# Expert weights in 16 KB runs and five places, stored guest results, and two engines copying the down sums

## The chip, the cores and the metric

The kernel runs on one core of a Trainium2 chip. The metric is the device time of one execution in microseconds; the kernel before has a median of 2391.82 us over 3 runs (2386.54 to 2393.46). All data are float32.

## The reference, cut to what matters

The input is 256 tokens of width 1024. A first block (a mixer and a mixture of 32 experts, 4 chosen for each token) is followed by a second block of two layers, which also has 256 context tokens. The part that the change touches is the mixture of experts, and the projection of the context tokens with `w_in_2` of the second block's first layer.

```
def moe_ffn(h, router_w, router_b, w_mlp1, b_mlp1, w_mlp2, b_mlp2):
    ...
    top_vals, top_idx = lax.top_k(logits, TOP_K)
    top_w = jax.nn.softmax(top_vals, axis=-1)
    combine = jnp.einsum('tk,tke->et', top_w, jax.nn.one_hot(top_idx, N_EXPERTS, dtype=jnp.float32))
    def expert_step(acc, params):
        w1, b1, w2, b2, gate_e = params
        u = xt @ w1 + b1
        glu = jnp.minimum(u[:, ::2], SWIGLU_LIMIT)
        lin = jnp.clip(u[:, 1::2], -SWIGLU_LIMIT, SWIGLU_LIMIT)
        a = glu * jax.nn.sigmoid(SWIGLU_ALPHA * glu) * (lin + 1)
        out = a @ w2 + b2
        return acc + gate_e[:, None] * out.astype(jnp.float32), None
```

An expert has a first matrix of 1024 x 2048 (8.4 MB) and a second of 1024 x 1024 (4.2 MB); the 32 experts together have 403 MB, and all of it is read once.

## The kernel before

**The expert stage** (`mixture`, from some 250 to 1240 us of the span) works on pairs of experts, one pair a *round*, with 128 gathered token places for the pair. There are 15 rounds written out (`ROUNDS`) and a loop for those that the routing adds; in the profiled execution the loop runs once, so there are 16 rounds. A round has 12 *steps*: eight up steps (`up`, L2219, the first matrices) and four down steps (`down`, L2231, the second). Each step uses 1 MB of weights of each of the two experts. Between step 7 and step 8 PE gathers the next pair's tokens (L2170), turns the hidden values (L2179) and adds biases (L2184); in steps 2 and 4 it adds the last round's output back (L2240). After step 11 the two banks of down sums are copied to `moe_y` by ScalarE, one after the other (L2383). The next round's first biases (`early_biases`) wait for both copies, as they write the same two banks.

**Weights.** SyncE issues the loads (`moe_load`, L1883): 1 MB each, 128 partitions x 8 KB. A place in SBUF holds one of them, and there are eight places: four in `moe_ring`, four in `ring`, the buffer of four slots that the other stages use. For the first round there are four places more, two of them in `b_tok_c`. `halves_done` counts steps; the loads of a step are issued when the step four before it has been computed:

```
sp.wait_ge(halves_done.sem, i * steps + (LEAD + step - 3))
for j in (2 * step, 2 * step + 1):
    self.moe_load(sp, j, experts_of[j % 2], i)
```

PE waits for a step's two pieces before the step (`step_landed`). Twelve pieces are loaded ahead of the stage.

**The guest.** Into the 15 rounds the projection of the context tokens is woven (`guest_projection`): 41 chunks of `w_in_2` pass through a room in `moe_ring`, are split into a high and a low part by ScalarE (L1802) and VectorE (L1829) and multiplied (L1852). Which turn comes next is set by `alternate`, which spreads 45 guest turns over 210 turns of the rounds on each engine. Its results stay in SBUF: in `b_tok_c` (128 x 2 x 2048) and in the second halves of `gq`, `gk`, `gg` and `lr`.

**The hand-over.** When all but the last two steps are done, SyncE refills the four slots of `ring` with the next weights (`refill`, L432). In the second block's first layer (`project`) one DMA within SBUF copies `b_tok_c` into the layer's token tile (`kept`, L561). ScalarE makes the high parts of the slots (L539), VectorE the low parts (L548), and PE multiplies (L770). VectorE's norms of the context tokens (L2994) are the first to read what `kept` copied.

Of the kernel before, what the change touches and what calls it, by code (L numbers as in the profile page):

```python
# [56 lines left out]
MOE_PLACES, MOE_EXTRA, LEAD = 8, 4, 6  # L57
# [165 lines left out]
class Builder:  # L223
# [42 lines left out]
    def allocate(self):  # L266
        nc = self.nc
        self.banks = self.ctx.enter_context(nc.psum_tensor("banks", [P, 8, 512], F32))
# [4 lines left out]
        self.n_loaded = 0  # L273
        self.sums_ready = self.counter("sums_ready")
# [464 lines left out]
    def project(self, layout, width, tok, feat, clear=None, constants=None, head=None, norms=None, bufs=None, opened=0, kept=None):  # L739
# [3 lines left out]
        chunks, kept_at = len(layout), self.n_loaded + 16  # L743
# [8 lines left out]
        with ExitStack() as ctx, self.stage() as block:  # L752
# [80 lines left out]
            def _(dve):  # L833
# [3 lines left out]
                if norms:  # L837
                    asking, l, here = norms
                    flat = self.h[:, 0, :].rearrange("p (h d) -> p h d", d=HD)
                    turns = self.norms_vector(dve, tok, flat, self.cond[:, 0:4, 0:8], asking, l, here, kept_at)  # L840
# [267 lines left out]
    def attention(self, heads, units, side):  # L1108
# [7 lines left out]
        with ExitStack() as ctx, self.stage() as block:  # L1116
# [21 lines left out]
            @block.sync  # L1138
            def _(sp):
                self.refill(sp, SLOTS)  # L1140
                for j in range(2):
                    self.moe_load(sp, j, j % 2, 0)
                self.refill(sp, len(side["chunks"]) - SLOTS)
# [245 lines left out]
    def first_block(self):  # L1389
        nc = self.nc  # L1390
        self.held, self.held_tok = ExitStack(), ExitStack()
        with ExitStack() as moe, ExitStack() as first:
            bufs = self.split_buffers("pr", 2, first, "right")
            self.opening("b_ada", "norm1_g", bufs)
            self.moe_landed = [self.counter(f"moe_landed{i}").sem for i in range(MOE_PLACES + MOE_EXTRA)]
# [3 lines left out]
            self.norm_out_project(lambda sp: [self.moe_load(sp, j, j % 2, 0) for j in range(2, 6)])  # L1399
# [286 lines left out]
    def hold_tokens(self):  # L1686

        hold = lambda name, shape: self.sb(name, shape, ctx=self.held, side="right")
        gq, gk = (hold(f"b2_{n}0", [P, 2 * S]) for n in ("gq", "gk"))
        gg, lr = hold("b2_gg0", [P, 2, 2 * S]), hold("b2_lr0", [32, 2 * S])  # L1690
        return self.sb("b2_tok_c", [P, 2, TOKW], ctx=self.held_tok, side="right"), gq, gk, gg, lr

    def experts(self):
# [3 lines left out]
        with ExitStack() as ctx:  # L1697
# [14 lines left out]
            self.tokens = self.hold_tokens()  # L1712
            self.first_place = self.sb("moe_first_place", [P, 2, 2], ctx=ctx)
            self.rms_modulate("norm2_g", 3, 4, lambda sp: [self.moe_load(sp, j, j % 2, 0) for j in (6, 7)])
            self.mixture(self.route(comb, comb_t, b2, ctx), comb_t, b2, ctx)

    def guest_projection(self, halves_done):
# [5 lines left out]
        tok_c, gq, gk, gg, lr = self.tokens  # L1723
        feat = [gq[:, S:2 * S], gk[:, S:2 * S], gg[:, 0, S:2 * S], gg[:, 1, S:2 * S], lr[:, S:2 * S]]
        spare = self.moe_more[2][:, :, :].rearrange("p a (b c) -> p (a b) c", c=SPAN)
        raw = spare[:, 0:GUEST_SLOTS, :]
        his, los = (self.over(f"guest_{part}", [P, 2, SPAN], self.moe_more[2], 4 * SPAN * (GUEST_SLOTS + 2 * b), F32R)
# [33 lines left out]
        needed, copies, last = [], 0, {4: 0, 5: 0}  # L1761
        for x in range(n):
            needed.append(max(last[b] for b in outs(x)))
            if ends[x]:
                for b in outs(x):
                    copies += 1
                    last[b] = copies

        def sync(sp):
            for turn in range(n + 4):  # L1770
                if turn == 0:
                    sp.wait_ge(halves_done.sem, LEAD + 3)
                if turn < n:
# [4 lines left out]
                    for c0, width in columns:  # L1778
                        sp.dma_start(dst[:, :, at:at + width], w[:, k:k + kn, c0:c0 + width])\
                            .then_inc(landed[turn % GUEST_SLOTS], 16)  # L1780
                        at += width
                yield

        def scalar(act):
            for turn in range(n + 4):
# [19 lines left out]
                if 0 <= x < n and ends[x]:  # L1805
                    kind, i, *_ = plan[x]
                    act.wait_ge(sums.sem, sums.at(x + 1))
                    for t, b in enumerate(outs(x)):
                        if kind == "tok":
                            op = nc.scalar.copy(tok_c[:, t, SPAN * i:SPAN * i + SPAN], self.bank[b][:, :])  # L1810
                        else:
                            op = nc.scalar.copy(feat[i], self.bank[b][0:plan[x][4], 0:S])
# [3 lines left out]
        def vector(dve):  # L1816
            for turn in range(n + 4):
# [16 lines left out]
        def tensor(pe):  # L1834
            for turn in range(n + 4):
# [23 lines left out]
        return dict(turns=n + 4, sync=sync, scalar=scalar, vector=vector, tensor=tensor)  # L1859
# [1836 lines left out]
```

## Time and profile before

| what | value |
|---|---|
| median of 3 runs | 2391.82 us |
| the profiled execution | 2393.04 us |
| its span, first to last instruction | 2391.3 us |
| PE busy over the span | 2260.6 us, 95% |
| DMA moved over the span | 619.29 MB, 259 GB/s on average |
| expert weights, loads of 1024 KB | 382 recorded in the trace |

An engine's busy time is a share of the whole span; stages have different limits, so the DMA share is read by slice: slices 6 to 20 of 40 stand at nine tenths or more and move 412 to 420 GB/s, those from the 22nd on, after the expert stage, 78 to 190. A row of the waits names the engine that waited, what released it, the total, the number of waits and the longest. A DMA row counts packets: here one packet is one contiguous run, and each DMA adds 16 short ones (under 512 B) that signal its end.

### The profile page before, as it was taken

The page shows a single profiled execution, that of the slowest core. Times are in us where ns is not written, and L with a number is a line of the kernel's source. Part 1 is how long each engine was busy: PE and PEld are TensorE (multiplying, and loading weights), DVE is VectorE, ACT ScalarE, POOL GpSimd, SP SyncE. Part 2 cuts the span into 40 slices and gives each one's busy share as a digit, 9 for nine tenths or more (in the row PEclk, how much of TensorE's full clock was granted, in tenths as well). Part 3 has the DMA queues.
Part 4 walks back from the last instruction along what each step waited for, and adds up shares of the span by engine and source line. Part 5 has one row for each costly group of instructions (what it writes and reads, how often), then busy time and mean ns, then how long its engine had stood idle before and what let it go on. Part 6 is the DMA issues. An engine that isn't in the chain of part 4 may idle for free. (4 is left out here: it accounts for less than half of the span.)

```text
span 2391.3 us, 32696 instructions
## 1 busy us (share of the span) xinstructions
PE 2260.6 (95%) x13332; PEld 1425.4 (60%) x13332; DVE 961.1 (40%) x1734; ACT 661.7 (28%) x1062; POOL 117.1 (5%) x136
## 2 busy tenths in 40 slices
PE   7999999999999999999989988999999999989998
PEld 4866443334344444444447554678888878458997
DVE  3455322221122122221236665644344454656664
ACT  3343211110111111111034554342121253454333
POOL 0200000000000000000000041200000100111001
PEclk9999999999999999999999999999999999999999
DMA  9577799999999999999995444232332324445652
GB/s 347 159 290 271 293 414 417 420 419 420 415 413 412 420 418 419 419 419 418 420 359 190 141 142 151 78 89 79 106 106 78 107 79 146 156 145 142 177 180 84
DMA packets 238644, 619.29 MB, mean 259 GB/s; under 512 B 13696, under 2 KB 165248, under 8 KB 180000
## 3 DMA queue, kind: packets, MB, share of 16 engines
q1 hardware_dynamic: 238496, 617.21, 68.6%
q8 instruction: 106, 1.74, 0.3%
q14 instruction: 42, 0.34, 0.0%
HBM read 614.01 MB, written 1.05 MB: 257 GB/s over the span
## 5 line engine op out<-in xcount | busy, mean ns | idle before, releaser
L2219 PE MATMUL banks<-moe_ring,moe_x 128*64 128x512 f32 (+1 forms) x1296 | 233.7, 595 | 12.8 <-DMA moe_ring<-in_w_mlp 12.8
L2859 PE MATMUL banks<-ff_xhi,ff_whi 128*128 128x512 f32 (+1 forms) x704 | 238.7, 339 | 7.1 <-DVE ff_xlo L2755 6.4
L2859 PE MATMUL banks<-ff_xhi,ff_wlo 128*128 128x512 f32 (+1 forms) x704 | 237.6, 338 | 0.0
L2859 PE MATMUL banks<-ff_xlo,ff_whi 128*128 128x512 f32 (+1 forms) x704 | 237.5, 337 | 0.0
L2219 PE MATMUL banks<-ring,moe_x 128*64 128x512 f32 (+1 forms) x1248 | 219.8, 595 | 0.2 <-DMA ring<-in_w_mlp 0.2
L548 DVE TENSOR_TENSOR ff_wlo<-ring,ff_whi 128x2048 fp32r<-128x2048 f32 (+2 forms) x72 | 152.1, 2112 | 97.3 <-ACT ff_whi L539 94.9
L2463 DVE SCALAR_TENSOR_TENSOR res<-banks,mod,res 128x256 f32<-128x256 f32 x136 | 59.6, 480 | 276.8 <-PE banks L2240 266.6
L2219 PEld LDWEIGHTS banks<-moe_ring,moe_x 128*64 128x64 f32 (+1 forms) x1296 | 71.7, 126 | 156.9 <-issue 155.7
L539 ACT CAST ff_whi<-ring 128x2048 fp32r<-128x2048 f32 (+2 forms) x72 | 126.8, 1761 | 124.8 <-PE banks L2891 118.3
L2219 PEld LDWEIGHTS banks<-ring,moe_x 128*64 128x64 f32 (+1 forms) x1248 | 66.8, 126 | 142.3 <-issue 142.2
L2859 PEld LDWEIGHTS banks<-ff_xhi,ff_whi 128*128 128x128 f32 x704 | 134.3, 191 | 24.0 <-DVE ff_xlo L2755 6.2
L2859 PEld LDWEIGHTS banks<-ff_xlo,ff_whi 128*128 128x128 f32 x704 | 134.3, 191 | 13.9
L2859 PEld LDWEIGHTS banks<-ff_xhi,ff_wlo 128*128 128x128 f32 x704 | 134.3, 191 | 13.9
L1829 DVE TENSOR_TENSOR guest_wlo<-moe_ring,guest_whi 128x512 fp32r<-128x512 f32 (+1 forms) x41 | 28.0, 684 | 282.1 <-ACT guest_whi L1802 282.1
L2891 PE MATMUL banks<-ff_hid_hi,ff_whi 128*128 128x512 f32 (+1 forms) x352 | 119.2, 339 | 0.4 <-DVE ff_wlo L548 0.3
L2891 PE MATMUL banks<-ff_hid_lo,ff_whi 128*128 128x512 f32 (+1 forms) x352 | 118.3, 336 | 0.0
L2891 PE MATMUL banks<-ff_hid_hi,ff_wlo 128*128 128x512 f32 (+1 forms) x352 | 118.3, 336 | 0.0
L2231 PE MATMUL banks<-ring,moe_hid 128*64 128x512 f32 (+1 forms) x640 | 116.8, 597 | 0.0
L2231 PE MATMUL banks<-moe_ring,moe_hid 128*64 128x512 f32 (+1 forms) x640 | 113.2, 594 | 0.0
L1802 ACT CAST guest_whi<-moe_ring 128x512 fp32r<-128x512 f32 (+1 forms) x41 | 25.1, 613 | 311.5 <-DMA moe_ring<-in_w_in 311.5
L548 DVE TENSOR_TENSOR pr_wlo<-ring,pr_whi 128x2048 fp32r<-128x2048 f32 (+1 forms) x34 | 75.8, 2229 | 84.2 <-ACT pr_whi L539 84.2
L770 PE MATMUL banks<-pr_whi,pr_xhi 128*128 128x512 f32 (+3 forms) x272 | 101.3, 372 | 6.9 <-DVE pr_xlo L2755 5.2
(479 smaller groups left out, 3750.1 us busy)
## 6 DMA issues: line engine op xcount, KB each, us to landing
moe_ring<-in_w_mlp SPq DMA_DIRECT2D x194, 1024.0 KB, 12.6
ring<-in_w_mlp SPq DMA_DIRECT2D x188, 1024.0 KB, 11.3
ring<-in_w_ada SPq DMA_DIRECT2D x64, 1024.0 KB, 5.0
ring<-in_w_ffn_in SPq DMA_DIRECT2D x88, 512.0 KB, 5.1
ring<-in_w_in SPq DMA_DIRECT2D x60, 512.0 KB, 4.9
ring<-in_w_out SPq DMA_DIRECT2D x24, 512.0 KB, 4.6
ring<-in_w_ffn_out SPq DMA_DIRECT2D x32, 384.0 KB, 3.2
front<-in_w_ada SPq DMA_DIRECT2D x8, 1024.0 KB, 15.3
```

Source lines behind the costliest of these rows:

```text
L539: self.nc.scalar.copy(self.piece(bufs[0], x % depth, kn, width), src)\
L548: self.nc.vector.tensor_tensor(self.piece(bufs[1], x % depth, kn, width), src, self.piece(bufs[0], x % depth, kn, width).bitcast(F32), ALU ...
L770: mm = nc.tensor.matmul(target(g, out), a, b, start=(k == 0 and term == 0), stop=(k == KC - 1 and term == 2))
L1802: nc.scalar.copy(buffer(his[:, x % 2, :], x), buffer(raw[:, x % GUEST_SLOTS, :], x))\
L1829: nc.vector.tensor_tensor(buffer(los[:, x % 2, :], x), buffer(raw[:, x % GUEST_SLOTS, :], x), buffer(his[:, x % 2, :], x).bitcast(F32), AL ...
L2219: mm = nc.tensor.matmul(u_bank[o][c:c + n_cols, :], x[:, kk, c:c + n_cols], piece(i, 2 * kk + m)[:, 512 * o:512 * o + 512], start=False, s ...
L2231: mm = nc.tensor.matmul(y_bank[o][c:c + n_cols, :], hid[:, 2 * part + r, c:c + n_cols], piece(i, 2 * (ups + part) + m)[:, at:at + 512], st ...
L2463: return nc.vector.scalar_tensor_tensor(r, source, self.mod[:, 5, d, 0:1], r, ALU.mult, ALU.add)
L2859: mm = nc.tensor.matmul(bank[:, 0:width], w[:, k, :], xp[:, k, :], start=(k == 0 and term == 0), stop=(k == KC - 1 and term == 2))
L2891: mm = nc.tensor.matmul(self.bank[d][:, 0:width], w[:, k - k0, :], hp[:, k, :], start=(k == 0 and term == 0), stop=(k == fp - 1 and term = ...
```

## The change

Each expert load becomes 2 MB: 128 partitions x 16 KB, two rows of a first matrix or four of a second, so that one piece serves one expert for two steps. There are five places of 2 MB (three in `moe_ring`, two in `ring`), and a sixth for the first round, which the guest then uses as its room. Six pieces are loaded ahead, the same bytes as before. PE waits for pieces ahead of every even step, and SyncE issues two pieces whenever an even count of steps is done. The added loop (the 16th round) uses four of the places. The guest's results go from PSUM to a small buffer and from there to DRAM in nine DMAs; the second block's first layer reads them back in six. Of the two banks of down sums ScalarE copies the first and VectorE the second. The refill for the second block waits for all steps, where before it waited for all but two. `LEAD`, an offset in the step count, goes; `n_pairs` holds the pairs beyond the written-out rounds.

```diff
-MOE_PLACES, MOE_EXTRA, LEAD = 8, 4, 6
+MOE_PLACES, MOE_FIRST, MOE_PIECES = 5, 6, 12
...
+        self.dram["kept_tok"] = nc.dram_tensor("kept_tok", (P, 2, TOKW), F32, kind="Internal").ap()
+        self.dram["kept_feat"] = nc.dram_tensor("kept_feat", (P, 5, S), F32, kind="Internal").ap()
...
-            self.tokens = self.hold_tokens()
+            self.guest_room = self.sb("guest_room", [P, 2, KC * CW], ctx=ctx)
+            self.guest_out = self.sb("guest_out", [P, 2, 2, SPAN], ctx=ctx)
...
+                x = turn - 5
+                if x in taken_at:
+                    kind, i, *_ = plan[x]
+                    sp.wait_ge(taken.sem, taken.at(taken_at[x]))
+                    src = out[:, nth[x] % 2, :, :]
+                    if kind == "tok":
+                        dst = self.dram["kept_tok"][:, :, SPAN * i:SPAN * i + SPAN]
+                    else:
+                        src, dst = src[0:plan[x][4], 0, 0:S], self.dram["kept_feat"][0:plan[x][4], i, :]
+                    sp.dma_start(dst, src).then_inc(kept.sem, 16)
...
     def moe_spot(self, i, j):
-        if isinstance(i, int) and i == 0 and j < MOE_PLACES:
-            return (j if j < MOE_PLACES // 2 else MOE_PLACES // 2 + j), 16
-        return (j + 4) % MOE_PLACES, i * 48 + 16 * ((j + 4) // MOE_PLACES)
+        if not isinstance(i, int):
+            place = (MOE_PLACES - 1, 0, 1, 2)[j % 4]
+            before = len([g for g in range(MOE_PIECES * ROUNDS) if self.moe_spot(g // MOE_PIECES, g % MOE_PIECES)[0] == place])
+            return place, (i - ROUNDS) * 48 + 16 * (before + j // 4 + 1)
+        g = MOE_PIECES * i + j
+        if g < MOE_FIRST:
+            return (0, 1, 2, MOE_PLACES, 3, 4)[g], 16
+        return (g - MOE_FIRST) % MOE_PLACES, 16 * ((g - MOE_FIRST) // MOE_PLACES + 2)
+
+    def moe_next(self, g):
+        return {0: 6, 1: 7, 2: 8, 3: None, 4: 9, 5: 10}.get(g, g + MOE_PLACES)
...
     def moe_load(self, sp, j, expert, i):
-        if j < 2 * KC:
-            w = self.dram["w_mlp1"][0].rearrange("e (c p r) n -> e c r p n", p=P, r=2)[own, j // 4, j // 2 % 2, :, :]
+        if j < KC:
+            w = self.dram["w_mlp1"][0].rearrange("e (c p r) n -> e c p (r n)", p=P, r=2)[own, j // 2, :, :]
         else:
-            w = self.dram["w_mlp2"][0].rearrange("e (c p r s) n -> e c r p (s n)", p=P, r=2, s=2)[own, (j - 16) // 4, j // 2 % 2, :, :]
+            w = self.dram["w_mlp2"][0].rearrange("e (c p r) n -> e c p (r n)", p=P, r=4)[own, (j - KC) // 2, :, :]
...
                 def up(i, tiles, kk):
-                    step_landed(i, kk)
+                    if kk % 2 == 0:
+                        step_landed(i, kk // 2)
...
                 def down(i, tiles, part):
-                    step_landed(i, ups + part)
+                    if part % 2 == 0:
+                        step_landed(i, (ups + part) // 2)
...
-                    for c in range(2):
-                        nc.scalar.copy(y[:, 512 * c:512 * c + 512], y_bank[c][:, :]).then_inc(y_taken.sem, 1)
+                    nc.scalar.copy(y[:, 0:512], y_bank[0][:, :]).then_inc(y_taken.sem, 1)
...
+                    dve.wait_ge(halves_done.sem, i * steps + steps)
+                    nc.vector.tensor_copy(y[:, 512:D], y_bank[1][:, :]).then_inc(y_taken.sem, 1)
...
                 def rounds():
                     own = {0: range(FIXED)}
-                    for i in range(ROUNDS):
-                        for turn in range(TURNS):
-                            if turn in STEP_TURNS:
-                                nth = i * steps + STEP_TURNS.index(turn)
-                                if nth < 2:
-                                    first_step(nth + 6)
-                                at, step = (nth + 4) // steps, (nth + 4) % steps
...
+                    for nth in range(ROUNDS * TURNS):
+                        if nth % TURNS in STEP_TURNS:
+                            done = nth // TURNS * steps + STEP_TURNS.index(nth % TURNS) + 1
+                            if done % 2 == 0:
+                                sp.wait_ge(halves_done.sem, done)
+                                for g in (self.moe_next(done - 2), self.moe_next(done - 1)):
+                                    if g and g < MOE_PIECES * ROUNDS:
...
+                                        self.moe_load(sp, j, own[at][j % 2], at)
...
-                with sp.Fori(ROUNDS, n) as i:
-                    e = [expert_of(sp, i * 2 + m) for m in range(2)]
-                    for step in range(steps):
-                        load_step(i, step, e)
-                sp.wait_ge(halves_done.sem, n * steps + (LEAD - 2))
+                with sp.Fori(0, n) as i:
+                    e = [expert_of(sp, (i + ROUNDS) * 2 + m) for m in range(2)]
+                    for j in range(MOE_PIECES):
+                        sp.wait_ge(halves_done.sem, (i + ROUNDS) * steps + (j - 4 + 2 if j >= 4 else j - 2) // 2 * 2)
+                        self.moe_load(sp, j, e[j % 2], i + ROUNDS)
+                sp.wait_ge(self.guest_kept.sem, self.guest_kept.at(9 * 16))
+                sp.wait_ge(halves_done.sem, (n + ROUNDS) * steps)
                 self.issue_end = len(self.plan)
                 self.refill(sp, SLOTS)
...
                 def kept(sp):
                     if context_out:
-                        self.load(sp, tok[:, 2:4, :], tok_c[:, :, :])
+                        sp.dma_start(tok[:, 2:4, :], self.dram["kept_tok"][:, :, :]).then_inc(self.kept_landed, 16)
+                        for f in range(5):
+                            dst = feat[f][:, S:2 * S]
+                            sp.dma_start(dst, self.dram["kept_feat"][0:dst.shape[0], f, :]).then_inc(self.kept_landed, 16)
```

## Rows read from the trace of the kernel before

**Rows 1.** Page: mean busy share of the 16 DMA engines in 40 slices, tenths.

```profile
DMA  9577799999999999999995444232332324445652
```

**Rows 2.** Waits of PE, 290 to 1230 us: total us, times, longest us.

```profile
PE banks L2184 <- ACT moe_y L2383: 17.7, 15, 1.2
PE banks L2219 <- DMA moe_ring<-in_w_mlp: 12.8, 14, 1.9
```

**Rows 3.** DMA view, 290 to 1235 us: packets, MB; queue with share of 16 engines.

```profile
DMA packets 67037, 393.08 MB, mean 416 GB/s; under 512 B 7784, under 2 KB 17526, under 8 KB 20614
q1 hardware_dynamic: 66978, 392.26, 101.0%
```

**Rows 4.** DMA view, windows of 15 us starting at 284, 764, 1199.

```profile
DMA packets 1215, 6.03 MB, mean 402 GB/s; under 512 B 128, under 2 KB 512, under 8 KB 512
DMA packets 1534, 6.09 MB, mean 406 GB/s; under 512 B 803, under 2 KB 803, under 8 KB 803
DMA packets 865, 6.32 MB, mean 421 GB/s; under 512 B 95, under 2 KB 95, under 8 KB 95
```

**Rows 5.** DMA view, windows of 60 us starting at 700 and at 1130.

```profile
DMA packets 4897, 24.93 MB, mean 415 GB/s; under 512 B 416, under 2 KB 1952, under 8 KB 1952
DMA packets 3455, 25.18 MB, mean 420 GB/s; under 512 B 383, under 2 KB 383, under 8 KB 383
```

**Rows 6.** Timeline of PE, one round: start us, us, instructions, idle before.

```profile
1119.10 7.09 PE L2219 MATMUL banks<-ring,moe_x 128*64 128x512 f32 x32
1126.12 0.50 PE L1852 MATMUL banks<-guest_whi,guest_xhi 128*128 128x512 f32 x1
1127.63 1.89 PE L2240 MATMUL banks<-moe_back,moe_y 128*128 128x256 f32 x8
1149.38 3.65 PE L2219 MATMUL banks<-moe_ring,moe_x 128*64 128x512 f32 x16 [0.47 <-DMA moe_ring<-in_w_mlp]
1152.96 4.04 PE L2170 MATMUL banks<-moe_sel,moe_turned_h 128*128 128x128 f32 x32
1167.33 7.04 PE L2231 MATMUL banks<-moe_ring,moe_hid 128*64 128x512 f32 x32
```

**Rows 7.** Groups by line: count, busy us, mean ns, idle before.

```profile
L2383 ACT COPY moe_y<-banks 128x512 f32<-128x512 f32 x32 | 17.2, 589 | 170.2 <-PE banks L2231 170.2
L905 DVE COPY b_qk<-banks 128x512 f32<-128x512 f32 x4 | 2.8, 692 | 0.8 <-PE banks L881 0.8
```

**Rows 8.** Windows: engines' busy us, PEclk, DMA share, GB/s; then SP's DMA issues.

```profile
248.00:252.00 4.00, 4.00 (x24) 2.19 (x24) 0.09 (x1) 0.74 (x2) 0.00 (x0) 1.00 0.01 6
252.00:256.00 4.00, 4.00 (x30) 2.32 (x26) 0.00 (x0) 0.00 (x0) 0.00 (x0) 1.00 0.24 49
268.00:272.00 4.00, 4.00 (x20) 2.03 (x18) 1.75 (x4) 0.62 (x1) 0.00 (x0) 1.00 0.01 4
254.08 6.40 SPq L1883 DMA_DIRECT2D moe_ring<-in_w_mlp  x4
274.12 4.24 SPq L1883 DMA_DIRECT2D ring<-in_w_mlp  x4
```

**Rows 9.** End of the expert stage: SP's issue, a 2 us window, ACT, DVE.

```profile
1227.23 7.34 SPq L432 DMA_DIRECT2D ring<-in_w_in  x10
1230.00:1232.00 2.00, 2.00 (x12) 0.72 (x10) 0.00 (x0) 0.00 (x0) 0.00 (x0) 1.00 1.11 339
1234.11 1.07 ACT L2383 COPY moe_y<-banks 128x512 f32<-128x512 f32 x2 [10.09 <-PE banks L2231]
1240.71 1.90 ACT L539 CAST pr_whi<-ring 128x2048 fp32r<-128x2048 f32 x1 [4.23 <-PEq L252]
1246.05 1.91 ACT L539 CAST pr_whi<-ring 128x2048 fp32r<-128x2048 f32 x1
1262.59 1.91 ACT L539 CAST pr_whi<-ring 128x2048 fp32r<-128x2048 f32 x1 [3.40 <-PE banks L770]
1272.35 0.65 DVE L2994 TENSOR_TENSOR h<-b_tok 128x512 f32<-128x512 f32 x1
```

More of the change, by code:

```diff
@@ L1140, in _ @@
                 self.refill(sp, SLOTS)
-                for j in range(2):
-                    self.moe_load(sp, j, j % 2, 0)
+                self.moe_load(sp, 0, 0, 0)
                 self.refill(sp, len(side["chunks"]) - SLOTS)
@@ L1760, in guest_projection @@
         outs = lambda x: [4, 5] if plan[x][0] == "tok" else [4 + plan[x][1] % 2]
-        needed, copies, last = [], 0, {4: 0, 5: 0}
+        needed, copies, last, taken_at = [], 0, {4: 0, 5: 0}, {}
         for x in range(n):
@@ L1767, in guest_projection @@
                     last[b] = copies
+                taken_at[x] = copies
+        nth = {x: m for m, x in enumerate(taken_at)}
         def sync(sp):
-            for turn in range(n + 4):
+            for turn in range(n + 6):
                 if turn == 0:
-                    sp.wait_ge(halves_done.sem, LEAD + 3)
+                    sp.wait_ge(halves_done.sem, 4)
                 if turn < n:
@@ L1816, in vector @@
         def vector(dve):
-            for turn in range(n + 4):
+            for turn in range(n + 6):
                 if turn == 0:
@@ L1834, in tensor @@
         def tensor(pe):
-            for turn in range(n + 4):
+            for turn in range(n + 6):
                 x = turn - 2
@@ L2327, in _ @@
                 n = trips(pe)
-                with pe.Fori(ROUNDS, n) as i:
-                    for _ in pair(i, even):
-                        pass
-                put_first(n)
-                put_second(n)
+                with pe.Fori(0, n) as i:
+                    for _ in pair(i + ROUNDS, even):
+                        pass
+                put_first(n + ROUNDS)
+                put_second(n + ROUNDS)
             @block.scalar
@@ L2392, in _ @@
                 n = trips(act)
-                with act.Fori(ROUNDS, n) as i:
-                    for _ in pair(i):
+                with act.Fori(0, n) as i:
+                    for _ in pair(i + ROUNDS):
                         pass
@@ L2511, in _ @@
                 n = trips(dve)
[L2512 to L2513 removed]
+                with dve.Fori(0, n) as i:
+                    for _ in pair(i + ROUNDS, even, even):
                         pass
                 for d0 in range(0, KC, 2):
[L2516 removed]
+                    add_put(n + ROUNDS, d0)
             @block.sync
             def _(sp):
[L2520 to L2524 removed]
```

117 lines of the change are left out of this document (48 added, 69 removed).

## The prediction

> **What bounds the kernel now.** Read the page's DMA slices first: from the sixth to the 21st digit, the expert stage, the queue is busy all the time [rows 1]. The DMA view of 290 to 1235 us says the same in one number, a share of 101.0% [rows 3]: there is no gap in which another byte could be moved. Then read PE's waits for that stage [rows 2]. PE stands still for only 30.5 us out of 940: 17.7 us in 15 waits for the copies of the down sums, 12.8 us in 14 waits for weights. So two limits lie within a few per cent of each other. The queue's is the longer one, since it has no gap and PE has. What the change does to the time is what it does to the microseconds of the queue between about 275 us, where its last gap ends, and the end of the stage, plus what it adds between the last transfer and the last step.
>
> **What a packet costs.** I took the DMA view in 62 windows of 15 us from 284 us on; the first, the one with most packets and the last stand in [rows 4]. In each of them 16 engines had 15 us, 240 engine-us. A least-squares line through all 62, 240 us = a x packets + b x bytes, gives a = 10.9 ns for a packet and b = 36.55 ns for 1000 bytes. The middle row tests it: 1534 x 10.9 ns + 6.09 MB x 36.55 = 16.7 + 222.6 = 239.3 us; the last one gives 9.4 + 231.0 = 240.4. By thirds of the stage a is 12.1, 10.7 and 9.0 ns. The two windows of 60 us [rows 5] alone give less: 1442 more packets go with 0.25 MB less, at 960 us / 25.18 MB that is 9.5 us, 6.6 ns for each.
>
> **The change part by part.**
>
> *16 KB runs.* Two loads of 1 MB are 256 data packets and 32 that signal the end (the pure window has 383 of those in 3455, one in nine); one load of 2 MB is 128 and 16. 144 packets fewer are 144 x 10.9 ns = 1.57 engine-us, 0.098 us over 16 engines. By 275 us the weights of eight steps, 16.8 MB, have been moved; the other 386 MB are 184 loads of 2 MB: 184 x 0.098 = **18.0 us** less. In GB/s that is 420 before and 428 after. Lower bound 0 (no 16 KB packet stands in this trace, and its cost may be that of two of 8 KB), with [rows 5] 11, upper bound 20 with 12.1 ns. I take 18, from the fit over the whole stage.
>
> A second, weaker witness: the Trainium skill (DMA: Bandwidth & Descriptors, section on the iDMA fabric) lists 408.7 GB/s for a load stream of 4 KB rows alone on its HBM stack. An estimate from that page and the 419.7 GB/s of 8 KB packets here would put 16 KB at 425, worth 12 us, and the sum below at about 2 us slower than before. No run here shows 4 KB rows.
>
> *Guest results through DRAM.* Four stores of 512 KB in 2 KB runs, four of 128 KB and one of 32 KB in 1 KB runs are 2.65 MB in 1712 packets with their ends. At a and b: 18.7 + 97.0 = 115.7 engine-us, **+7.2 us** in a queue without gaps. Bounds 0 (where PE is the later one, the queue has room) and 14 (a write to DRAM at twice a read; the stretch shows none). Reading them back falls in a stage where the queue is half idle, below.
>
> *Pieces for two steps.* Now step 7 waits for its own 2 MB, as the 0.47 us at 1149.38 in [rows 6]. After, steps 6 and 7 wait together for 4 MB, so the same bytes are needed one step earlier. A step is 3.51 us (1119.10 to 1126.12 for two). Inside the stage this costs nothing as long as the queue goes on, because the period is the queue's; at the last round it stays: **+3.5 us**, bounds 0 and 3.5.
>
> *Five places.* From the landing of the pieces for steps 6 and 7, five places are 10.49 MB, 24.4 us of queue. The places of steps 8 and 9 come free after 7.0 us for two steps and 14.4 us from the gathering to the end of step 9 (1152.96 to 1167.33), 21.4 us, with 1.5 us more for each guest turn between (1126.12 to 1127.63), and the first byte comes 1.0 us behind an issue: SP issues at 254.08, and the 0.24 of the 4 us to 256 are busy [rows 8]. That is 22.4, 23.9 or 25.4 us with no, one or two guest turns; only with two the queue runs dry, for 1 us, and guest turns come every 4.7 turns. **+1 us** over the stage, bounds 0 and 6.
>
> *The 16th round* has four places, two pairs in turn. A pair's transfer is 9.8 us; its successor in the same place is issued when PE has done its two steps (7.0, 8.9 with an added-back half), 1 us before it moves. Most pairs fit; behind the gathering the next one comes 21.4 + 1.0 us after the landing, where two pairs last 19.6. **+2.5 us**, bounds 0 and 6.
>
> *Two engines copy.* ScalarE's copies take 0.589 us each, one after the other; a copy of the same shape from PSUM takes VectorE 0.692 us [rows 7]. PE's wait goes from 1.18 to about 0.8 us. Behind VectorE's new wait stand only its guest halves, which wait for ScalarE anyway. While the queue sets the period, only the last round gives this back: **-0.4 us**; bound -6.2, if PE set all 16.
>
> *The start.* Before, the queue has two gaps, 247.5 to 255 and 267 to 275 us [rows 8], between the pieces loaded ahead and the first places free. After, it waits for the second step (259.6 us) and then for the sixth (277.3), with three pieces, 14.7 us, between: gaps of 13 and 3 us for 16 before. **0**, bounds -2 and +2.
>
> *The hand-over.* The refill is issued behind the last step (1234.1) and not at 1227.23 [rows 9]. It moves 339 GB/s, so the first slot of 1 MB lands after 1.0 + 3.1 us and some tail, about 1239; ScalarE takes it up at 1240.71, held by the stage's end. The second lands 3 us later and is taken at 1246.05. Six reads of 2.65 MB (8 us) follow where one copy of 2 MB did; the fifth slot then lands near 1257 and is wanted at 1262.59, VectorE reads the kept tokens at 1272.35. **0**; without this cover up to 7.
>
> The sum is -18.0 + 7.2 + 3.5 + 1 + 2.5 - 0.4 = -4.2 us. PE can follow: it has 12.8 us of waits for weights to give. From the profiled execution's 2393.04 us that is 2388.8; the median of the runs lies 1.2 us below the profiled one, so I predict **2387.6 us**.
>
> **The rivals.**
>
> *Long packets pay less than the fit says* (slower). The fit's slope comes from windows with the guest's short runs; if their price is their own, 16 KB saves little. For it: the 6.6 ns of [rows 5], and that a falls from third to third of the stage. Against: fitted apart over the same 62 windows, a run under 2 KB takes 31 ns, one of 2 KB 85 and one of 8 KB 310, and 10.9 + 36.55 for each 1000 bytes gives 85.8 and 310.3 for the last two. Its price is the gain alone: 1.65 us for each ns, costs of 13.8 stay. Below 4 ns the kernel is slower by over 7 us. With 0 to 4 ns: 2398 to 2405 us. The Trainium skill (DMA: Bandwidth & Descriptors, why small descriptors are slow) gives some three bus cycles for each packet; as an estimate 3 in 259 for 8 KB, worth about 6 us here, and the sum would be 8 us slower. The 10.9 ns of the fit don't agree with it.
>
> *The coarse pieces cost nothing and PE gains too* (faster). 10.5 MB of places against 8.4 may carry the queue and PE past each other's peaks; then 3.5, 1 and 2.5 fall away, and PE's shorter waits count in half of the rounds: -18 + 7.2 - 3 = -13.8, 2378 us. For it: PE's wait for weights is under 1.9 us each [rows 2]. Against: PE must have twice as much landed at once.
>
> *The hand-over shows.* If the first slots and the read-back come late, 7 us are added: 2394.6, no change. Against it: the 1.7 us and more of cover above.
>
> **How the numbers follow.** The forecast, 2381 to 2394, has 0.47; the faster rival 0.25; the slower one 0.18; the hand-over 0.10. A difference under 0.3% (7.2 us) can't be told from none: faster means below 2384.6, slower above 2399.0. Faster takes the second rival and 0.06 of the forecast's edge, slower 0.15 of the first rival and 0.01 of the others; 0.53 is left for no change. The range reaches into both outer rivals, 2377 to 2402.
>
> **What would show it.** Half as many loads, of 2048 KB, and 427 to 429 GB/s in windows without guest chunks; at 420 the first rival holds. PE's waits for weights fewer but longer, ahead of even steps, in total about 20 us; waits at L2184 near 0.8 us each; a last round some 3 us longer than now; the refill some 7 us after its old place, with ScalarE's first cast still behind the stage's end. The prediction is wrong if the rate stays, if the queue shows gaps after 290 us, or if PE waits for weights in the second block's first layer.

## The result: 1.6% slower, and the profile after

The kernel after takes 2427.7 us, median of 4 runs (2424.59 to 2432.79); the kernel before, run beside it, 2391.0. The ratio is 1.0158, 95% interval 1.0133 to 1.0182. The prediction was 2387.6 us, so it missed by 40 us and on the wrong side, above its range of 2377 to 2402. The profiled execution took 2429.36 us, its span 2427.3.

The page of the kernel after, slices of DMA and the loads of the experts' weights (engine, tile, count, KB each, us to landing):

```profile
DMA  9587799999999999999778534232332324445652
DMA packets 213328, 622.46 MB, mean 256 GB/s; under 512 B 10848, under 2 KB 163488, under 8 KB 179264
moe_ring<-in_w_mlp SPq DMA_DIRECT2D x117, 2048.0 KB, 12.9
ring<-in_w_mlp SPq DMA_DIRECT2D x74, 2048.0 KB, 12.7
```

The loads are half as many and twice as large, as meant. Slices 20 and 21 no longer stand at nine tenths [rows 1]. What PE waited for between 290 and 1280 us (total us, times, longest us):

```profile
PE banks L2238 <- DMA moe_ring<-in_w_mlp: 34.7, 16, 12.5
PE banks L2238 <- DMA ring<-in_w_mlp: 12.1, 10, 2.7
PE banks L2202 <- DVE moe_y L2522: 8.9, 11, 0.9
```

The waits for weights grew from 12.8 us, longest 1.9 [rows 2], to 46.8, longest 12.5. The waits for the copied sums halved. Next, the same 870 us of both kernels in one row each, before first (window, length, busy us of PE, PEld, DVE, ACT and POOL, granted clock, DMA share, GB/s):

```profile
300.00:1170.00 870.00, 843.34 (x4702) 359.51 (x4702) 185.94 (x515) 103.45 (x234) 0.00 (x0) 1.00 1.02 418
```

```profile
300.00:1170.00 870.00, 829.99 (x4610) 359.65 (x4608) 189.71 (x513) 90.93 (x209) 0.00 (x0) 0.99 0.99 413
```

The queue that had no gap has some now, and moves 413 GB/s although its packets are longer. Windows of after show the full rate, a dry queue and a fallen clock apart:

```profile
569.00:584.00 15.00, 15.00 (x69) 6.55 (x66) 2.35 (x5) 0.62 (x1) 0.00 (x0) 1.00 1.01 429
744.00:748.00 4.00, 4.00 (x20) 1.30 (x19) 0.18 (x1) 0.00 (x0) 0.00 (x0) 1.00 0.49 137
1190.00:1194.00 4.00, 4.00 (x22) 1.29 (x18) 0.00 (x0) 0.00 (x0) 0.00 (x0) 1.00 0.00 0
1202.00:1206.00 4.00, 0.00 (x0) 0.00 (x0) 0.00 (x0) 0.00 (x0) 0.00 (x0) 0.53 0.98 418
```

Where the queue is full it moves 429 GB/s. At 744 us it is half empty; from 1186 to 1196 it stands still; then PE stands still. The copies of the down sums, which end a round, begin at 1174.4 (15th) and 1234.1 us (16th) before, and at 1194.5 and 1272.9 after. The rows, the 15th of before first (its 16th stands in [rows 9]), then both of after:

```profile
1174.41 1.07 ACT L2383 COPY moe_y<-banks 128x512 f32<-128x512 f32 x2 [10.09 <-PE banks L2231]
```

```profile
1194.52 0.58 ACT L2402 COPY moe_y<-banks 128x512 f32<-128x512 f32 x1 [10.09 <-PE banks L2251]
1272.89 0.58 ACT L2402 COPY moe_y<-banks 128x512 f32<-128x512 f32 x1 [10.09 <-PE banks L2251]
```

So 20.1 us were lost in 15 rounds and 18.7 in the 16th alone. What lies behind the stage, from the last copy to the end of the span, is 1157.2 us before and 1154.4 after.

**One round, followed.** Timeline of PE in after (start us, us, instructions, idle before), and SyncE's next issue:

```profile
721.21 1.09 PE L2238 MATMUL banks<-ring,moe_x 128*64 128x512 f32 x1 [2.80 <-DMA moe_ring<-in_w_mlp]
722.09 1.06 PE L2238 MATMUL banks<-ring,moe_x 128*64 128x512 f32 x1
724.93 0.59 PE L2238 MATMUL banks<-ring,moe_x 128*64 128x512 f32 x1
731.52 4.04 PE L2188 MATMUL banks<-moe_sel,moe_turned_h 128*128 128x128 f32 x32
738.44 3.65 PE L2251 MATMUL banks<-moe_ring,moe_hid 128*64 128x512 f32 x16
747.29 7.04 PE L2251 MATMUL banks<-ring,moe_hid 128*64 128x512 f32 x32
747.66 0.87 SPq L1901 DMA_DIRECT2D moe_ring<-in_w_mlp  x2
```

Step 6 begins at 721.21, when the last piece of its pair has landed. Steps 6 and 7 last until 731.52, 10.3 us instead of 7.0: a guest turn lies between them, and behind the wait the first matmuls take 1.06 to 1.09 us instead of 0.59. The gathering takes 6.9 us, steps 8 and 9 with a second guest turn 8.9. The next loads are issued 26.5 us after the landing, and their first byte moves 1.0 us later by [rows 8]. Five places carry 10.49 MB, 24.4 us at 429 GB/s, so about 3 us are missing; the window at 744, half empty, holds two of them. Of rounds 2 to 15 this is the only one with two guest turns in that stretch, and its gap is the deepest ahead of the end of round 15. With one guest turn, as in the next round, the issue comes 24.7 us behind the landing (786.8 to 811.46) and the queue is dry for a shorter time.

SyncE at the end of the stage, and its own wait there (us in total, times, longest us):

```profile
1173.01 24.13 SPq L1901 DMA_DIRECT2D ring<-in_w_mlp  x2
1197.32 1.50 SPq L1901 DMA_DIRECT2D moe_ring<-in_w_mlp  x3
SPq L2548 <- PE banks L2251: 21.1, 1, 21.1
```

The first row merges two issues: the last of round 15, at 1173.01, and the first of round 16, which ends 24.13 us later. Between them SyncE stands for 21.1 us, in order, behind its own waits (L2548) for steps after which there is nothing left to load.

### The profile page after: what moved, and what is told of

It reads as the page before. It is cut to its first block and busy times, and to the rows that moved or that the text cites. A ratio compares the mean times of both kernels' runs of the same rounds, so it can differ in the third digit from the quotient of the medians.

```text
span 2427.3 us, 32065 instructions
## 1 busy us (share of the span) xinstructions
PE 2269.8 (94%) x13332; PEld 1436.4 (59%) x13332; DVE 969.6 (40%) x1750; ACT 652.3 (27%) x1046; POOL 114.9 (5%) x136
## 2 busy tenths in 40 slices
DMA packets 213328, 622.46 MB, mean 256 GB/s; under 512 B 10848, under 2 KB 163488, under 8 KB 179264
## 3 DMA queue, kind: packets, MB, share of 16 engines
q1 hardware_dynamic: 213184, 620.41, 67.4%
## 5 line engine op out<-in xcount | busy, mean ns | idle before, releaser
L2238 PE MATMUL banks<-moe_ring,moe_x 128*64 128x512 f32 (+1 forms) x1568 | 379.3, 606 | 20.7 <-DMA moe_ring<-in_w_mlp 13.9
L2238 PE MATMUL banks<-ring,moe_x 128*64 128x512 f32 (+1 forms) x976 | 271.5, 606 | 26.1 <-DMA moe_ring<-in_w_mlp 20.8
L2238 PEld LDWEIGHTS banks<-moe_ring,moe_x 128*64 128x64 f32 (+1 forms) x1568 | 115.6, 128 | 195.9 <-issue 194.9
L2251 PE MATMUL banks<-moe_ring,moe_hid 128*64 128x512 f32 (+1 forms) x784 | 185.2, 595 | 0.0
L2238 PEld LDWEIGHTS banks<-ring,moe_x 128*64 128x64 f32 (+1 forms) x976 | 80.3, 128 | 140.3 <-issue 124.4
L2871 PEld LDWEIGHTS banks<-ff_xhi,ff_whi 128*128 128x128 f32 x704 | 134.0, 190 | 23.9 <-DVE ff_xlo L2767 6.2
L2251 PE MATMUL banks<-ring,moe_hid 128*64 128x512 f32 (+1 forms) x496 | 136.3, 595 | 0.0
L2359 ACT COPY moe_x<-banks 128x256 f32<-128x256 f32 x68 | 25.3, 373 | 364.7 <-PE banks L2188 364.7
L1810 ACT CAST guest_whi<-guest_room 128x512 fp32r<-128x512 f32 (+1 forms) x41 | 25.2, 615 | 315.2 <-DMA guest_room<-in_w_in 314.4
```

Of the source, the lines that this page charges most:

```text
L1810: nc.scalar.copy(buffer(his[:, x % 2, :], x), buffer(raw[:, x % GUEST_SLOTS, :], x))\
L2238: mm = nc.tensor.matmul(u_bank[o][c:c + n_cols, :], x[:, kk, c:c + n_cols], piece(i, kk // 2 * 2 + m)[:, 2 * D * (kk % 2) + 512 * o:2 * D ...
L2251: mm = nc.tensor.matmul(y_bank[o][c:c + n_cols, :], hid[:, 2 * part + r, c:c + n_cols], piece(i, KC + part // 2 * 2 + m)[:, at:at + 512], ...
L2359: nc.scalar.copy(dst, misc(half)[:, 0:PAIR * k].rearrange("p (k c) -> p k c", k=k))\
L2871: mm = nc.tensor.matmul(bank[:, 0:width], w[:, k, :], xp[:, k, :], start=(k == 0 and term == 0), stop=(k == KC - 1 and term == 2))
```

## Experiments

Theory at the start: the coarse pieces cost what the long runs gain, and more. Rivals: the stores, the two engines' copies, or long runs that don't pay.

**The parts, one at a time.** *drain_gone* is after without SyncE's waits for steps behind which nothing is loaded:

```diff
-sp.wait_ge(halves_done.sem, done)
+due = [g for g in (self.moe_next(done - 2), self.moe_next(done - 1)) if g and g < MOE_PIECES * ROUNDS]
+if due:
+    sp.wait_ge(halves_done.sem, done)
```

> The changed kernel, but SyncE waits for an even count of steps only where a load follows. Theory 'coarse places' (the 16 KB runs pay, the places and their release lose it again): in the changed kernel SyncE stands behind its waits for the last two counts of the 15th round, so the first four loads of the 16th round come together behind its last step; PE waits 12.5 us there and its clock falls to half. Without those waits that goes: 2405 to 2415 us, the 16th round 62 to 66 us instead of 78. Rival 'the loop's four places': the queue is dry there anyway, the wait only moves to the next steps: 2422 to 2428.

Measured: 2421.1 us, ratio 1.0110 (1.0086 to 1.0134), between both expectations. The 16th round shrank from 78.4 to 67.3 us; the rounds of that execution ahead of it were later than after's, so 6.6 us came through in the medians. That figure is rough: the ratios, 1.0158 and 1.0110, lie 11 us apart, each give or take 6.

*no_stores* is after without the nine stores and without ScalarE's waits for them; the second block reads other bytes of the same size.

> The changed kernel without the nine stores of the guest's results (left out; the second block reads weights of the same size in their place, so the output is not the reference's). Theory 'queue': 7 us less in the expert stage, 2418 to 2423. Rival 'coarse places alone': the queue has gaps, so the stores lie in them and cost nothing: 2426 to 2430.

Measured: 2421.1 us, ratio 1.0118 (1.0101 to 1.0135). In the medians the stores cost 6.6 us, close to the 7.2 forecast.

*y_alone* is before with the copies on two engines and nothing else:

```diff
-for c in range(2):
-    nc.scalar.copy(y[:, 512 * c:512 * c + 512], y_bank[c][:, :]).then_inc(y_taken.sem, 1)
+nc.scalar.copy(y[:, 0:512], y_bank[0][:, :]).then_inc(y_taken.sem, 1)
...
+nc.vector.tensor_copy(y[:, 512:D], y_bank[1][:, :]).then_inc(y_taken.sem, 1)
```

> The kernel before with the two-engine copy of the down sums alone. Both theories: PE's wait goes from 1.18 to 0.8 us in each round. Where the queue sets the period, only the last round gives it back: 2389 to 2391. Rival 'PE sets the period': 16 x 0.4, 2384 to 2386.

Measured: 2392.3 us, ratio 0.9999 (0.9988 to 1.0011). Its waits of PE, 290 to 1230 us:

```profile
PE banks L2219 <- DMA moe_ring<-in_w_mlp: 15.1, 14, 2.0
PE banks L2184 <- DVE moe_y L2502: 12.1, 15, 0.9
```

PE got 5.6 us back at the copies [rows 2], and 3.0 of them went into waits for weights (2.3 in the row above, 0.7 at pieces in `ring`). Nothing was gained, as expected where the queue sets the period.

*runs_8k* was to shorten the runs to 8 KB by the access pattern alone.

> The changed kernel with the same 2 MB loads, places and waits, but each load as 128 x 2 runs of 8 KB. Theory 'coarse places': a full queue moves 428 GB/s with runs of 16 KB and 420 with 8 KB, so this is slower than the changed kernel by up to 18 us: 2433 to 2446. Rival 'the long runs pay nothing, or cost': the same as the changed kernel or faster, 2420 to 2430.

Measured: 2427.3 us. It has 213328 packets, as after: the two halves of each run lie one behind the other and were moved as one packet. It tells nothing of the runs, and is a second measurement of after. *runs_8k_two* asks for the halves as two transfers:

```diff
-w = ...rearrange("e (c p r) n -> e c p (r n)", p=P, r=2)[own, j // 2, :, :]
+for half in range(2):
+    w = ...rearrange("e (c p r) n -> e c r p n", p=P, r=2)[own, j // 2, half, :, :]
```

> The kernel after, with each 2 MB piece of an expert's weights loaded as two transfers of 1 MB whose runs are 8 KB long, into the two halves of the same place, behind the same waits. Five places, stores and copies stay. Theory (the long runs do pay, some 420 to 428 GB/s, and the loss comes from the coarse places): without the long runs 943.7 MB take some 18 us longer where the queue is full, less what its gaps swallow: 2433 to 2446 us, and full windows of 15 us at 419 to 421 GB/s. Rival (the length of a run doesn't matter in this stage, since the gaps have already taken the queue off the path): 2422 to 2430 us, the same as after.

Measured: 2439.7 us, ratio 1.0202 (1.0185 to 1.0219), with 240981 packets. The long runs do pay, 12 us of the 18 in a queue with gaps. The rival that they don't is out. This run is 48 us slower than before; less the stores' 6.6, some 40 us are left for the coarse pieces. (The 943.7 MB of the expectation is a slip: the experts' weights are 403 MB.)

**The grain, from both sides.** *coarse_wait* is before, with PE waiting ahead of each even step for the pieces of two; *coarse_both* also asks for two steps' loads at once. *four_places* is drain_gone with four places in turn.

```diff
-step_landed(i, kk)
+if kk % 2 == 0:
+    step_landed(i, kk)
+    step_landed(i, kk + 1)
```

> The kernel before (8 KB runs, eight places, loads asked for step by step), in which PE waits ahead of every even step for the pieces of both its steps. Only the grain of PE's wait is changed. Theory (a wait for two steps' pieces is half as frequent and twice as long, and the granted clock falls behind such waits): the later start of a pair costs 3.5 us once and the clock some 5 to 10: 2394 to 2405 us. Rival (the queue sets the round's period and PE catches up whatever the grain of its waits): 2389 to 2393 us.

> As coarse_wait, and SyncE asks for two steps' loads together once both of their places have been read, so that eight places of 1 MB go free in pairs, as four of 2 MB would; the runs stay 8 KB. Theory (places that go free in pairs leave the queue with too little asked for): gaps in each round, 2415 to 2450 us. Rival (the grain of the places is no cost and the long runs, the stores or the end of the stage are): 2395 us or less.

> The kernel after without SyncE's empty waits (as drain_gone, 2421.1 us), with four places of 16 KB in turn where it has five. Theory (the number of coarse places sets how long the queue is dry between a place's last reading and the next load's first packets): the queue has gaps in every round, 1.5 to 3 us a round more: 2440 to 2470 us. Rival (four places of 2 MB are cover enough, and what the kernel lost was PE's clock and the end of the stage): within 6 us of drain_gone, 2415 to 2427 us.

Measured: 2460.2 us, ratio 1.0287 (1.0269 to 1.0306); 2527.4, 1.0575 (1.0557 to 1.0593); 2537.5, 1.0619 (1.0588 to 1.0650). All three went beyond even what the theory expected. In coarse_wait not a byte, packet or matmul differs from before, and the time is 69 us longer. Its waits of PE, 290 to 1230 us, one of them in PE's timeline, and a window behind it:

```profile
PE banks L2221 <- DMA moe_ring<-in_w_mlp: 49.3, 14, 4.4
1145.66 6.60 PE L2221 MATMUL banks<-moe_ring,moe_x 128*64 128x512 f32 x16 [3.48 <-DMA moe_ring<-in_w_mlp]
1164.00:1168.00 4.00, 4.00 (x21) 1.35 (x20) 0.00 (x0) 0.58 (x1) 0.00 (x0) 1.00 0.21 86
```

There is one wait of some 3.5 us a round. Behind this one the step takes 6.60 us for 3.65, at the lower clock, and 18 us after it (1145.66 to 1164) the queue has a gap of 3 to 4 us. Rounds take 67 us instead of 62. What the prediction priced as a start 3.5 us later, once, is paid in every round.

*fine_halves* comes from the other end: after, with its five places cut into ten of 1 MB, waited for and released step by step. In *fine_waits* PE's waits are fine and the releases coarse.

```diff
-if kk % 2 == 0:
-    step_landed(i, kk // 2)
+step_landed(i, kk)
...
-if done % 2 == 0:
-    sp.wait_ge(halves_done.sem, done)
+due = [self.moe_next(h) for h in (2 * done - 2, 2 * done - 1)]
```

> The kernel after with its five places cut into ten of 1 MB with 8 KB runs: PE waits for one step's halves at a time and SyncE asks for the next loads after every step, without empty waits. The stores and the two engines' copies stay. Theory (the coarse grain is the loss: a pair of steps waited for and freed at once): the time of before plus the stores' 7 us, 2392 to 2404 us, PE's waits for weights under 1.5 us each and no fall of the granted clock in the stage. Rival (the loss lies in what else the change brought, the later start, the stores, or the five places as such): 2420 us or more, as with runs_8k_two (2439.7).

> As fine_halves, but SyncE asks for the next loads only when both steps of a pair have been read, four of 1 MB at once; PE still waits step by step. Theory (with PE's waits fine, the later release alone costs less than both): between fine_halves and runs_8k_two, 2405 to 2430 us. Rival (ten places of 1 MB carry the coarse release, and PE's coarse wait is the whole loss): within 5 us of fine_halves.

Measured: 2394.3 us, ratio 1.0015 (1.0006 to 1.0025), and 2400.5, 1.0038 (1.0024 to 1.0052). The granted clock still fell twice in fine_halves, near 796 and 976 us, where PE waited 2.0 us for the copy of a guest result and 2.4 us for VectorE's moe_lin. Its waits for weights are at most 1.3 us, under the 1.5 expected. fine_waits lies between its two expectations. The same 870 us as above in fine_halves:

```profile
300.00:1170.00 870.00, 842.07 (x4696) 360.12 (x4694) 195.12 (x529) 96.05 (x220) 0.00 (x0) 1.00 1.02 418
```

That is before's row again. So the medians give a chain of steps from before: stores, copies and ten fine places +2.5 us, coarse releases in the 15 rounds +6, from there to runs_8k_two +39, long runs -12. The +39 are two things. The 15th copy begins at 1182.1 us in fine_waits and at 1205.2 in runs_8k_two: 23 us in the 15 rounds, where only PE's waits became coarse. The other 16 fall in the 16th round (61.4 and 77.4 us), where fine_waits still releases step by step, and runs_8k_two has SyncE's empty waits and coarse releases.

**Is it PE's slack?** *light_before* and *light_after* leave out the two low-order terms of the guest projection's products, so PE has some 40 us less to do.

```diff
-for term, (wp, xp) in enumerate(((hi, xhi), (lo, xhi), (hi, xlo))):
+for term, (wp, xp) in enumerate(((hi, xhi),)):
```

> The kernel before with the guest projection's two low-order terms left out (PE does one product in three there, some 40 us less of PE's work in the expert stage, the rest as it was). Both theories: the queue sets the stage's period, so little is gained, 2380 to 2391 us.

> The kernel after with the same two terms left out. Theory (coarse pieces cost time because PE has only some 4 us a round to catch up in; with 40 us less work the queue alone sets the stage, and the 16 KB runs come through less the stores and the last round): 2380 to 2400 us, so 28 us or more below the kernel after, and within 10 us of light_before. Rival (the gaps come from the places alone, whatever PE's slack): 2415 us or more.

Measured: 2392.0 us, ratio 1.0001 (0.9991 to 1.0010), and 2419.4, 1.0143 (1.0108 to 1.0177). light_before gained nothing. The theory of slack falls: light_after won 8 us, not 28. Its waits of PE, 290 to 1230 us:

```profile
PE banks L2238 <- DMA moe_ring<-in_w_mlp: 46.0, 18, 13.1
PE banks L2238 <- DMA ring<-in_w_mlp: 19.0, 11, 3.3
```

PE did less and waited more, and the clock fell behind more of its waits: between 300 and 1170 us it was below full in 13 windows of 5 us, in after in 6. PE waited in nearly every round and the queue was short in most. That points to neither alone as the bound, but to the loop between them: landing, reading, release, next load. The next two runs test it.

**What a place is held for.** The new theory: with few coarse places the time counts from a pair's landing to the release of the next pair, and guest turns lie in it. *guests_between* and *guests_within* are drain_gone with the guest turns at chosen steps:

```diff
-self.alternate((rounds(), TURNS * ROUNDS), (guest["tensor"](pe), guest["turns"]))
+self.between_pairs(rounds(), guest["tensor"](pe), guest["turns"])
...
+for nth in range(TURNS * ROUNDS):
+    next(rounds, None)
+    if nth % TURNS in (1, 5, 11) or nth in (73, 143):   # guests_within: (2, 6, 10), (74, 144)
+        next(guest, None)
```

> As drain_gone (2421.1 us), with the guest projection's turns no longer spread evenly but put behind the second step of a pair alone (behind steps 1, 5 and 9 of every round, with two more behind step 3), on all four engines. The work is the same. Theory (the queue runs dry because a place is held from its landing through a pair of steps, the gathering and the guest turns that fall in between, 26.2 us in the round that ends at 754.4, where five places carry some 24): without the guest turns in between the hold is 23 us, the gaps of the 15 rounds go, and the 16 KB runs come through: 2385 to 2405 us. Rival (the loss is the waits for four pieces at once and the clock behind them, wherever the guest's work stands): 2415 to 2425 us.

> As drain_gone, with the guest turns put where the theory wants them least: behind steps 2, 6 and 8 of every round, so that two of them lie between the landing of the pieces for steps 6 and 7 and the end of step 9 in every round. Theory (hold of a place): gaps of 1.5 us or more in every round, 2425 to 2450 us, 25 us or more above guests_between. Rival: 2415 to 2425 us, the same as drain_gone and as guests_between.

Measured: 2405.9 us, ratio 1.0067 (1.0044 to 1.0090), and 2445.8, 1.0233 (1.0207 to 1.0258). The first is 0.9 us above what the theory expected, the second inside it. The same work is 40 us apart by its place alone. The same 870 us for guests_between, then for guests_within:

```profile
300.00:1170.00 870.00, 836.10 (x4668) 363.31 (x4669) 195.93 (x529) 95.15 (x219) 0.00 (x0) 1.00 1.00 417
```

```profile
300.00:1170.00 870.00, 818.14 (x4506) 344.43 (x4504) 183.06 (x495) 90.04 (x209) 0.00 (x0) 0.98 0.96 399
```

In windows of 5 us over this stretch, those with a DMA share under 0.98 add up to 7 us of an idle queue in guests_between, 20 in drain_gone and 41 in guests_within (0.2 in before, 12 in after). That is the order of their times.

**What is left.** *six_last* gives the 16th round six places, with the guest's room, idle by then, as the sixth. *six_cut* also loads the pieces of steps 6 and 7 as halves, each waited for by its own step. *six_even* moves the two guest turns that were left over into the last written-out round.

```diff
-place = (MOE_PLACES - 1, 0, 1, 2)[j % 4]
+place = (MOE_PLACES, MOE_PLACES - 1, 0, 1, 2, 3)[j % 6]
...
+if j in (6, 7):
+    for half, sem in enumerate((self.moe_landed, self.moe_second)):
...
-if nth % TURNS in (1, 5, 11) or nth in (73, 143):
+if nth % TURNS in (1, 5, 11) or nth in (199, 209):
```

> As guests_between (2405.9 us), with six places in turn in the 16th round where it had four: the guest's room, idle by then, is the sixth, and SyncE waits for the pair of steps two pairs back. Theory (four places in the 16th round cost what the round is longer, 67.4 us against 59.7 in the kernel before): 2397 to 2402 us, a 16th round of 60 to 62 us. Rival (the 16th round is long for another reason, the drained start or the copies): 2403 us or more.

> As six_last, with the up pieces of steps 6 and 7 alone (one pair in six) loaded as two halves of 8 KB runs each, so that step 6 begins when its own halves have landed. Theory (what is left in the 15 rounds, 12.7 us of gaps behind 300 us in guests_between, comes from the hold of these two places): the hold is 2.5 us shorter, most of the gaps go, and the shorter runs give back 3 us: 2388 to 2396 us, 5 to 10 us below six_last. Rival (other pairs hold the queue up as much): no better than six_last within 3 us.

> As six_cut (2394.8 us), with the two guest turns that stood behind step 3 of rounds 6 and 11 moved into the last written-out round, where no guest chunk is loaded any more. Theory (the rounds that end at 619.1 and 932.0 in six_cut's trace are 5 us longer than the others because VectorE, in order, stood for a guest chunk ahead of its selections, PE waited 3.2 us for those, and the queue ran dry behind it): both go, 2383 to 2389 us, so below the kernel before by the clear part of the 16 KB runs' gain. Rival (those two rounds were long because the queue's lead was used up by then, and it will be lost in another round): 2391 to 2396 us.

Measured: 2399.3 us, ratio 1.0041 (1.0026 to 1.0056); 2394.8, 1.0009 (0.9998 to 1.0020); 2390.8, 0.9996 (0.9986 to 1.0005). six_last and six_cut lie in their ranges, though six_cut won 4.6 us where at least 5 were expected. The 16th round went from 67.4 to 58.6 us with six places. What the two extra guest turns cost shows in six_cut, where VectorE stands, in order, for a guest chunk ahead of the selections that PE waits for:

```profile
592.23 0.69 DVE L1849 TENSOR_TENSOR guest_wlo<-guest_room,guest_whi 128x512 fp32r<-128x512 f32 x1 [8.30 <-ACT guest_whi L1820]
594.52 5.47 PE L2212 MATMUL banks<-moe_sel,moe_turned_h 128*128 128x128 f32 x32 [3.25 <-DVE moe_sel L2466]
```

In six_even the two rounds fell from 66.9 and 66.5 us to 62.2 and 61.4, but the expectation of 2383 to 2389 us was missed: the median gave 4 us. Of the 9.8 us that these two rounds lost, the other 13 between the first copy and the last took 5.2 back, so the rival was right in part. Its 870 us:

```profile
300.00:1170.00 870.00, 844.84 (x4716) 366.90 (x4712) 196.28 (x529) 95.48 (x221) 0.00 (x0) 1.00 1.01 422
```

The queue moves 422 GB/s against before's 418, and its idle time adds up to 1 us. About 3 of these 4 GB/s are the stores (2.65 MB in 870 us), so of the long runs' gain little comes through; why not more stays open. The stage's last copy begins at 1230.3 us, 3.8 earlier than before. In the medians that is the time of before, within what can be told. No version here beats the kernel before.

## Why the prediction was wrong

The forecast failed at three terms of its sum: pieces for two steps, five places and the 16th round were mis-sized by far, and the clock was not in the sum. The five runs from drain_gone to six_even take causes away one after the other. Together they give back 36.9 us, the whole loss against before, though not the 4 us that were forecast as a gain:

| what is taken away | forecast of its cost | measured |
|---|---|---|
| SyncE's empty waits | none | 6.6 us |
| guest turns in the hold (guests_between) | +1 | 15.2 |
| two guest turns ahead of VectorE's selections (six_even) | none | 4.0 |
| four places in the 16th round | +2.5 | 6.6 |
| step 6 waiting for step 7's bytes | +3.5, once | 4.6, net of the shorter runs |

- *What bounds the kernel* was read rightly of before, a queue without a gap, but the prediction took this for a property of the stage that would stay ("inside the stage this costs nothing as long as the queue goes on"). It is a property of eight places released step by step, and coarse_wait shows how little it has to spare. "PE can follow" failed with it: PE's waits for weights grew to 46.8 us where about 20 were forecast.
- *16 KB runs*: the rate was right, 429 GB/s in full windows, where 427 to 429 were forecast. Of the term's 18 us, 12 came through (runs_8k_two against after). The fall of a by thirds (12.1, 10.7, 9.0) is not firm: thirds of 20, 20 and 22 windows, fitted as the whole was, give 12.6, 10.9 and 13.3. The estimate of 425 GB/s that the prediction drew from the Trainium skill (DMA: Bandwidth & Descriptors, section on the iDMA fabric) lies 4 below this trace's row.
- *Guest results through DRAM*: right in after, 6.6 us for 7.2. In fine_halves the stores, the copies and ten places cost only 2.5 us together, so the 6.6 is no fixed price.
- *Pieces for two steps* failed. +3.5 us was priced once, at the last round. It is paid in each round: 69 us in coarse_wait with eight places of 1 MB, and 23 us in the 15 rounds from fine_waits to runs_8k_two with five places of 2 MB.
- *Five places* failed, +1 us with a bound of 6. The hold was put together from the right parts, 22.4 to 25.4 us against 24.4 us of cover, but each part at its undisturbed length. Two guest turns are the exception, as it said, and yet the queue is short in nearly every round: its share falls below 0.98 in 22 of 174 windows of 5 us, 12 us idle by that share, or 24 us short of 429 GB/s by the bytes. With one guest turn the margin was 24.4 less 23.9, half a microsecond, and a short wait of PE or a fallen clock uses it up; in the round followed the clock fell and the hold was 26.5 us to the issue.
- *The 16th round* failed, +2.5 us with a bound of 6. In the trace it is 18.7 us longer, and the two runs that mend it gave back 13.2 in the medians (by the round's own length 11.1 and 8.8). I counted the loads that SyncE issues, and not the waits behind which it issues none.
- *Two engines copy*: right. PE's wait fell to 0.8 us, and y_alone shows no gain.
- *The start*: the first round ends 2.1 us later than before, just past the bound of 2. *The hand-over*: no cost, as forecast; the part behind the stage is 2.8 us shorter, so the cover held.
- The prediction had named a gap in the queue behind 290 us as the sign that it is wrong. That sign is there.
- None of the rivals describes what came. The time ended on the side of the slower one, but its cause, long packets that pay less, is not there.

What stays open: how the 36.9 us divide between the dry queue and the fallen clock. They come together: behind a long wait the clock is down, the steps take longer, and the places come free later. An upper estimate for the clock's direct part, from the granted clock in windows of 5 us of after, is 7 us between 300 and 1170 us and 9 us more up to 1280, part of it while PE stood still anyway. What the later releases then cost the queue is not in that, and no run held the clock up while the waits stayed.

## What to carry to other kernels

A queue without gaps says nothing of the lead that keeps it so. Before a transfer is made coarser, follow one place from its landing to the next issue, with all that lies between (other threads' turns, a gathering, a slower clock behind the wait), and compare it with what the other places carry; where the two lie within a microsecond or two, the difference can be paid in every round. Then move other work out of that hold first: here the same guest turns were worth 40 us by their place alone.

## What the hardware showed

- Granted clock: behind PE's waits of 2.38, 2.80, 2.13, 2.70, 12.49 and 3.01 us in after it was 0.50, the 1.2 GHz level, for some microseconds; in before's stage, with waits up to 1.9 us [rows 2], it stayed at 1.00. Not every wait of that size was followed by a fall: after 3.06 us at 617.69 in fine_halves it stayed at 1.00. PE, late for its data, was then slower as well. The Trainium skill (TensorE: Matmul & The Clock Gate, section on HAM oscillation) describes this in another kernel, where each wait for a DMA makes the next tile start at the lower clock. This trace agrees for the six waits above, with matmuls of 1.06 us for 0.59 behind the wait that ends at 721.21, and not for every wait.
- Two pieces of 8 KB that lie one behind the other on both sides are moved as one packet of 16 KB, even where the pattern names them apart (213328 packets in runs_8k and in after); two transfers were needed to have them as two (240981).
